# The gelu of the context slots written with a hyperbolic tangent, in a hybrid attention and PEER kernel on one core

## The chip, the cores and the metric

The kernel runs on one core of a Trainium2 chip. Five engines work side by side, each in the order of its own program, and wait for one another through semaphores: PE (TensorE, matrix products), DVE (VectorE), ACT (ScalarE, activation functions, which it evaluates from a table that has to be loaded), POOL (GpSimd, here also the issuer of the row gathers), and SP (weight loads). The metric is the device time of one launch in microseconds (us), the median of several runs.

## The reference, cut to what matters

Two streams go through two layers: 128 context tokens and 512 latent tokens. Each layer is attention of three kinds (A neighbourhood, B differential, C grouped), an output projection, and a PEER feed-forward part: each token picks 128 experts of 16,384 (8 heads, 16 each), and each expert is one neuron with an input row u and an output row v of 1024 numbers.

```python
def peer_ffn(h, wq, keys, u, v):
    ...
    g = jax.nn.softmax(sc, axis=-1)
    ...
    def one(args):
        xb, eb, gb = args
        a = jax.nn.gelu(jnp.einsum('tkd,td->tk', u[eb], xb))
        return jnp.einsum('tk,tkd->td', (a * gb.astype(a.dtype)), v[eb])
```

The gelu is the one with the hyperbolic tangent: gelu(x) = x/2 * (1 + tanh(c * (x + 0.044715 x^3))), with c = sqrt(2/pi).

## The kernel before, in words

Every engine's program is written out by hand as nested loops; nothing is reordered later. A layer has the stages `project` (20 weight windows), `attention` (40 pairs of score maps), `out_projection` (8 chunks), `norm`, `queries` (16 steps), and `experts` (4 blocks of latent tokens with 128 slots each, a slot being one expert for every token of the block).

The context tokens go their own way beside the latent ones. Their attention and their choice of experts are done in small steps that are put between the latent stream's (the generator `ctx_front`). Once the experts are chosen, 128 **context slots** a layer are worked off in small steps too, by the generators `ctx_slots` of ACT and DVE; `ROW_CALLS` says how many slots stand behind each window, pair, chunk and step. Layer 0 has 68 slots behind the last 30 pairs of attention, 23 in the output projection and 38 in the queries. Layer 1 has 28 in the projection, 60 in the 40 pairs of attention, 12 and 29. (The last call of each layer holds only the last addition.) The stage `experts` of the latent stream has no context slot in it.

One context slot s is:

- POOL gathers row s (u and v side by side, 8 KB a token) into one of three to six buffers, once the addition that last read that buffer is done (line 1910).
- DVE multiplies u by the token's row and sums into `cact_in` (line 1736, "the dot"), and signals `ctx_dot`.
- ACT applies gelu (line 1219), and multiplies by the slot's softmax weight `cweight` (line 1221), which gives `ccoef` and the signal `ctx_coef`.
- DVE adds `ccoef` times v to `csum` (line 1726, "the addition"). DVE does the addition of slot s right ahead of the dot of slot s+1.

In a pair of attention DVE takes the maxima of two score maps (line 1482, in kind A after adding the bias, line 1481), ACT takes the two exponents (line 1127), DVE the reciprocals of their sums (line 1487), and in kind B a sum of two maps (line 1493); POOL scales (line 1967), PE turns the maps and multiplies (lines 773 and 755), ACT copies out of PSUM (lines 1133 and 1142). The slots of the pair come last on ACT and on DVE. The roots of the norms are line 1086 on ACT, and line 1416 (ahead of it) and line 1418 (behind it) on DVE. In the output projection PE is line 798, DVE line 1524 and ACT the square of line 1062. In the queries ACT's copies are lines 1169 and 1173, and DVE sorts the scores (lines 1546 to 1578).

ACT holds one table of functions at a time. Where the next function is not in it, a table load (ACT_TABLE_LOAD) stands in ACT's program ahead of that instruction, put there when the kernel is built. Copy, Square and Identity are in every table that this kernel uses and never bring a load.

Of the kernel before, what the change touches and what calls it, by code (L numbers as in the profile page):

```python
# [10 lines left out]
ALU = mybir.AluOpType  # L11
ACT = mybir.ActivationFunctionType
AX_X = mybir.AxisListType.X

P = 128
D = 1024
# [21 lines left out]
SLOTS = HEADS * TOPK  # L38
# [75 lines left out]
A_MAPS = 2 * A_PAIRS  # L114
MOD_PAIR = 2
MOD_CYCLE = 5

BSUM_AT = 33
ROOT_AT = BSUM_AT + 3
# [135 lines left out]
def pair_mods(l, k):  # L255

    c, r = divmod(k - MOD_PAIR, MOD_CYCLE)
    if l + 1 == L or k < MOD_PAIR or c >= NCHUNK or r > 2:
# [4 lines left out]
def pair_chunk(l, k, r):  # L263

    c, x = divmod(k - MOD_PAIR, MOD_CYCLE)
    return c if l + 1 < L and k >= MOD_PAIR and c < NCHUNK and x == r else None
# [66 lines left out]
def ctx_root(l, what):  # L333
    return len(ROOTS) * l + ROOTS.index(what) + 1


def build(nc, a):
    with ExitStack() as ctx:
# [3 lines left out]
        def sem(name):  # L342
            return ctx.enter_context(nc.semaphore(name))
# [17 lines left out]
        def at(off, *shape):  # L361
            n = int(np.prod(shape))
            assert off + n <= WORK
            ap = work[:, off:off + n]
            names = "abcd"[:len(shape)]
            if len(shape) > 1:
                ap = ap.rearrange(f"p ({' '.join(names)}) -> p {' '.join(names)}",
                                  **{x: s for x, s in zip(names, shape)})
            return ap

        Q_AT, K_AT, H_AT, T_AT, O_AT_ = 0, 10240, 19200, 24320, 26880
        R_AT, M_AT, X_AT, TAIL = 30976, 37120, 38144, 40832

        qk = at(Q_AT, NQK, NLAT)
        vN = at(Q_AT + NQK * NLAT, LT, VW)
# [3 lines left out]
        bias = at(BIAS, 6, 896)  # L379
# [38 lines left out]
        crows = [at(x, 2 * D) for x in (R_AT, R_AT + 2 * D, R_AT + 4 * D, BIAS + 5376, BIAS, BIAS + 2 * D)]  # L418
        xrow, csum = at(X_AT, D), at(X_AT + D, D)
        cweight, cexpert = at(X_AT + 2 * D, P), at(X_AT + 2 * D + P, P).bitcast(U32)  # L420
        cact_in, cact_out, ccoef = (at(X_AT + 2 * D + (2 + i) * P, P) for i in range(3))
        assert X_AT + 2 * D + 5 * P <= TAIL

        def front_space(h_, qk_, v_, prob_, probT_, o_, keys_, scores_):
            return dict(h=at(h_, KC, P), qk=at(qk_, NQK, P), v=at(v_, VW), prob=at(prob_, KC, P),
# [7 lines left out]
        picks = [pick_space(R_AT + 1024, R_AT + 5120, TAIL + 512)] + [lat_pick] * L  # L433
# [26 lines left out]
        def col(name, i):  # L460
            return cols[:, FO[name] + i:FO[name] + i + 1]
# [70 lines left out]
        ctx_gexp = sem("ctx_gexp")  # L532
        ctx_picked = sem("ctx_picked")
        ctx_dot = sem("ctx_dot")
        ctx_gelu = sem("ctx_gelu")
        ctx_coef = sem("ctx_coef")
        ctx_added = sem("ctx_added")
        ctx_y = sem("ctx_y")
# [503 lines left out]
        def _(act):  # L1042
# [172 lines left out]
            def ctx_slots(l):  # L1215

                for s in range(SLOTS):
                    act.wait_ge(ctx_dot, SLOTS * l + s + 1)
                    act.activation(cact_out[:, s:s + 1], cact_in[:, s:s + 1], ACT.Gelu_apprx_tanh).then_inc(ctx_gelu, 1)  # L1219
                    act.wait_ge(ctx_gelu, SLOTS * l + s + 1)  # L1220
                    act.activation(ccoef[:, s:s + 1], cact_out[:, s:s + 1], ACT.Copy,  # L1221
                                   scale=cweight[:, s:s + 1]).then_inc(ctx_coef, 1)
                    yield
                yield

# [143 lines left out]
        def _(dve):  # L1369
            links, pick_links = [0], [0]  # L1370

            def link(ins):

                links[0] += 1
                ins.then_inc(dve_chain, 1)
                dve.wait_ge(dve_chain, links[0])
# [286 lines left out]
            def slot_weights(S, out, ready, count):  # L1663

                s2 = S["sel"].rearrange("p (h k) -> p h k", h=HEADS)
                g = S["gsum"][:, 0:HEADS]
                dve.wait_ge(ready, count)
                link(dve.tensor_reduce(g, s2, AX_X, ALU.add))
                link(dve.reciprocal(g, g))
                return dve.tensor_tensor(out.rearrange("p (h k) -> p h k", h=HEADS), s2,  # L1670
                                         g.unsqueeze(2).to_broadcast([P, HEADS, TOPK]), ALU.mult)
# [44 lines left out]
            def ctx_slots(l):  # L1716

                def add(s):

                    v = crows[CTX_BUF[l][0][s]][:, D:2 * D]  # L1720
                    dve.wait_ge(ctx_coef, SLOTS * l + s + 1)
                    if s == 0:
                        last = dve.tensor_scalar(csum, v, ccoef[:, 0:1], None, ALU.mult)
                    else:
                        dve.wait_ge(ctx_added, SLOTS * l + s)
                        last = dve.scalar_tensor_tensor(csum, v, ccoef[:, s:s + 1], csum, ALU.mult, ALU.add)  # L1726
                    last.then_inc(ctx_added, 1)

                for s in range(SLOTS):
                    if s:  # L1730
                        add(s - 1)
                    b = CTX_BUF[l][0][s]
                    ctx_loads[b] += 16
                    dve.wait_ge(ctx_row_in[b], ctx_loads[b])
                    u = crows[b][:, 0:D]
                    dve.scalar_tensor_tensor(u, u, 1.0, xrow, ALU.mult, ALU.mult,  # L1736
                                             accum_out=cact_in[:, s:s + 1]).then_inc(ctx_dot, 1)
                    yield
                add(SLOTS - 1)
                yield  # L1740
# [61 lines left out]
            def ctx_front(l):  # L1802
                C = spaces[l]
                if l:
                    for half in range(2):
                        ctx_add(l - 1, ("sum", l, half), 5 * KC, 4 * half)
                yield
                ctx_var(C["sd"][:, 0:P], ("sq", l, 0), D, P)
                yield
                ctx_affine(l, "norm1", 0)  # L1810
                yield
                if l == L:
                    return
                for _ in range(4):
                    yield
                ctx_var(C["cvar"], ("cn", l, 0), 64, 4 * P)
                yield
                dve.wait_ge(ctx_sd, ctx_root(l, "cn"))
                sd = C["sd"]
                link(dve.reciprocal(sd, C["cvar"]))  # L1820
                q, k = C["qk"][:, 0:3, :], C["qk"][:, 3, :]
                dve.scalar_tensor_tensor(q, q, col("qkgain", 2 * l), sd[:, 0:3 * P].rearrange("p (c t) -> p c t", t=P),
                                         ALU.mult, ALU.mult)
                dve.scalar_tensor_tensor(k, k, col("qkgain", 2 * l + 1), sd[:, 3 * P:4 * P], ALU.mult,
                                         ALU.mult).then_inc(ctx_fin, 1)
                yield
                for _ in range(4):
                    yield
                for hh in range(2):
                    ctx_top(l, "A", hh, 3)  # L1830
                yield
                ctx_share(l, "A", 6)
                yield
                yield
                ctx_top(l, "B", 0, 2)
                yield
                ctx_top(l, "B", 1, 2)
                ctx_top(l, "B", 2, 2)
                yield
                ctx_top(l, "B", 3, 2)  # L1840
                yield
                ctx_share(l, "B", 8)
                yield
                yield
                ctx_top(l, "C", 0, 3)
                yield
                ctx_top(l, "C", 1, 3)
                ctx_var(C["bvar"][:, 1, :], ("bn", l, 0), 64, 2 * P)
                yield
                ctx_share(l, "C", 6)  # L1850
                yield
                dve.wait_ge(ctx_sd, ctx_root(l, "bn"))
                link(dve.reciprocal(C["bvar"][:, 2, :], C["bvar"][:, 1, :]))
                ob = C["o"][:, 3:5, :].rearrange("p c t -> p (c t)")
                dve.scalar_tensor_tensor(ob, ob, col("subln", l), C["bvar"][:, 2, :], ALU.mult,
                                         ALU.mult).then_inc(ctx_fin, 1)
                yield
                yield
                for u in range(2):
                    yield  # L1860
                    ctx_add(l, ("out", l, u), 2 * KC, 4 * u)
                    yield
                ctx_var(C["sd"][:, 0:P], ("sq", l, 1), D, P)
                yield
                ctx_affine(l, "norm2", 3 * KC)
                yield
                for _ in range(10):
                    yield
                dve.wait_ge(kv_stored, 16 * 4 * (l + 1))
                for u in range(4):  # L1870
                    dve.wait_ge(*rd("ks", l, u))
                yield from choose(picks[l], C["scores"], cexpert, ctx_sub, ctx_chosen)
                slot_weights(picks[l], cweight, ctx_gexp, l + 1).then_inc(ctx_picked, 1)
                yield

            front = ctx_front(0)
# [229 lines left out]
```

## Time and profile before

| | |
|---|---|
| median of 3 runs | 4605.46 us (4605.34 to 4622.79) |
| profiled execution | 4594.36 us, of which the span of the trace 4592.3 us |
| ACT busy, instructions | 1430.9 us (31%), 4145 |
| DVE busy | 2843.0 us (62%) |
| PE busy | 3380.4 us (74%) |
| table loads on ACT | 202, of which 77 at line 1219 and 70 at line 1127 |

Where the stages lie in the trace, in us from its start, read from where their lines begin and end:

| stage | layer 0 | layer 1 |
|---|---|---|
| projection | up to 347 | 2510 to 2616 |
| attention | 384 to 797 | 2661 to 3017 |
| output projection | 797 to 885 | 3017 to 3092 |
| queries | 885 to 1083 | 3092 to 3260 |
| experts | 1083 to 2480 | 3260 to 4560 |

How to read it: in a timeline a row is the start, the duration, the engine, the line and the operation; in brackets stands how long the engine was idle ahead of it, and whose end ended the wait. A dot shows as two rows, the product (line 1736) and the read of the accumulator (0.08 us), whose end is the signal to ACT.

### The profile page before, as it was taken

The page shows a single profiled execution, that of the slowest core. Times are in us where ns is not written, and L with a number is a line of the kernel's source. Part 1 is how long each engine was busy: PE and PEld are TensorE (multiplying, and loading weights), DVE is VectorE, ACT ScalarE, POOL GpSimd, SP SyncE. Part 2 cuts the span into 40 slices and gives each one's busy share as a digit, 9 for nine tenths or more (in the row PEclk, how much of TensorE's full clock was granted, in tenths as well). Part 3 has the DMA queues.
Part 4 walks back from the last instruction along what each step waited for, and adds up shares of the span by engine and source line. Part 5 has one row for each costly group of instructions (what it writes and reads, how often), then busy time and mean ns, then how long its engine had stood idle before and what let it go on. Part 6 is the DMA issues. An engine that isn't in the chain of part 4 may idle for free.

```text
span 4592.3 us, 36915 instructions
## 1 busy us (share of the span) xinstructions
PE 3380.4 (74%) x11576; PEld 1653.8 (36%) x11576; DVE 2843.0 (62%) x5820; ACT 1430.9 (31%) x4145; POOL 1573.2 (34%) x1434
## 2 busy tenths in 40 slices
PE   7887555875788787887777964679677777777776
PEld 4566233332343333433222543334222322322222
DVE  1227666787655765665675776668775675674544
ACT  2213555212223322222222265732222222222222
POOL 1002444323333333333343263522343333343332
PEclk9898667888999999999999975689899999999999
DMA  7444775778999999999997765556899999999997
GB/s 256 159 164 147 294 281 203 299 258 314 396 400 408 403 399 397 398 395 415 414 413 299 250 237 184 182 178 238 312 410 416 421 413 407 420 412 416 420 415 294
DMA packets 229108, 1508.03 MB, mean 328 GB/s; under 512 B 25392, under 2 KB 27440, under 8 KB 63920
## 3 DMA queue, kind: packets, MB, share of 16 engines
q0 software_dynamic: 185504, 1353.53, 74.1%
q1 hardware_dynamic: 43408, 152.14, 9.1%
q8 instruction: 92, 1.51, 0.1%
q14 instruction: 104, 0.85, 0.0%
HBM read 1501.38 MB, written 4.19 MB: 328 GB/s over the span
## 4 chain that ended last, share of the span: by engine, by line
DMA 34%; PE 30%; DVE 20%; issue 8%; ACT 8%; POOL 1%; SPq 0%; DVEq 0%; ACTq 0%; POOLq 0%
DMA work<-expert_dram,work 32%; PE psum L858 16%; DVE work L1726 5%; DVE work L1687 5%; PE psum L886 4%; PE psum L703 3%; DVE work L1736 3%; PE psum L707 2%; ACT work L1127 2%; PE psum L798 2%; ACT work L1210 1%; DMA ring<-w_in_dram 1%; ACT work L1219 1%; ACT work L1201 1%; PE psum L812 1%
## 5 line engine op out<-in xcount | busy, mean ns | idle before, releaser
L858 PE MATMUL psum<-work 128*128 128x512 f32 x4096 | 1954.6, 623 | 650.4 <-ACT work L1210 650.2
L1687 DVE SCALAR_TENSOR_TENSOR work<-work,psum 128x1024 f32<-128x1024 f32 x1024 | 1247.9, 1220 | 1024.0 <-DMA work<-expert_dram,work 1020.8
L1928 POOL DMA_INDIRECT work<-expert_dram,work x1024 | 997.8, 974 | 1719.2 <-PE psum L858 1679.2
L858 PEld LDWEIGHTS psum<-work 128*128 128x128 f32 x4096 | 765.8, 196 | 1802.1 <-ACT work L1210 1010.6
L1201 ACT ACTIVATE work<-work 128x2 f32<-128x2 f32 x512 | 104.1, 203 | 1945.5 <-DVE work L1687 1945.2
L1910 POOL DMA_INDIRECT work<-expert_dram,work x256 | 394.9, 1542 | 626.2 <-DVE work L1726 586.9
L1726 DVE SCALAR_TENSOR_TENSOR work<-work 128x1024 f32<-128x1024 f32 x254 | 326.5, 1285 | 119.8 <-ACT work L1221 119.3
L1210 ACT ACTIVATE work<-const,work 128x128 f32<-128x128 f32 x1024 | 347.4, 386 | 0.8 <-PE psum L858 0.8
L1736 DVE SCALAR_TENSOR_TENSOR work<-work 128x1024 f32<-128x1024 f32 x256 | 312.3, 1220 | 18.4 <-DMA work<-expert_dram,work 18.2
L1967 POOL TENSOR_SCALAR work<-work,stat 128x640 f32<-128x640 f32 (+2 forms) x96 | 123.4, 1286 | 438.5 <-DVE stat L1487 433.8
L812 PE MATMUL psum<-work,ring 128*128 128x512 f32 x512 | 238.6, 622 | 24.4 <-ACT work L1080 24.4
L1204 ACT ACTIVATE work<-work 128x1 f32<-128x1 f32 x1024 | 245.7, 287 | 16.8
L1219 ACT ACTIVATE work<-work 128x1 f32<-128x1 f32 x256 | 51.8, 202 | 624.6 <-DVE work L1736 624.3
L773 PE MATMUL psum<-const,work 128*128 128x128 f32 x568 | 116.6, 349 | 167.4 <-ACT work L1133 145.6
L703 PE MATMUL psum<-work,ring 128*128 128x512 f32 x448 | 211.6, 618 | 18.9 <-ACT work L1080 13.6
L737 PE MATMUL psum<-work 32*128 32x512 f32 (+3 forms) x320 | 127.1, 883 | 123.8 <-ACT work L1127 121.8
L886 PEld LDWEIGHTS psum<-work,ring 128*128 128x128 f32 x1216 | 152.3, 204 | 30.8 <-issue 24.6
L886 PE MATMUL psum<-work,ring 128*128 128x128 f32 x1216 | 154.7, 288 | 11.4 <-DMA ring<-w_query_dram 9.7
L812 PEld LDWEIGHTS psum<-work,ring 128*128 128x128 f32 x512 | 100.6, 202 | 143.4 <-issue 140.3
L773 PEld LDWEIGHTS psum<-const,work 128*128 128x128 f32 x568 | 80.6, 176 | 198.7 <-ACT work L1133 156.4
L755 PE MATMUL psum<-work 128*64 128x128 f32 x1136 | 114.9, 371 | 47.6 <-ACT work L1142 47.4
L1127 ACT ACTIVATE work<-psum,stat 128x640 f32<-128x640 f32 (+2 forms) x160 | 119.0, 745 | 39.0 <-DVE stat L1482 37.8
(196 smaller groups left out, 3003.1 us busy)
## 6 DMA issues: line engine op xcount, KB each, us to landing
ring<-w_mod_dram SPq DMA_DIRECT2D x96, 512.0 KB, 5.0
ring<-w_in_dram SPq DMA_DIRECT2D x80, 512.0 KB, 5.1
ring<-w_query_dram SPq DMA_DIRECT2D x64, 512.0 KB, 5.5
work<-expert_dram,work POOLq DMA_INDIRECT x1280, 8.3
ring<-w_out_dram SPq DMA_DIRECT2D x32, 512.0 KB, 6.1
work<-rpb_dram POOLq DMA_DIRECT2D x2, 2688.0 KB, 12.6
xT<-xT_dram SPq DMA_DIRECT2D x1, 2560.0 KB, 11.7
work<-tables_dram POOLq DMA_DIRECT2D x2, 1024.0 KB, 5.5
```

Of the source, the lines that this page charges most:

```text
L703: last = pe.matmul(out, w[:, k, :], h[:, k, :], start=(k == 0), stop=(k == KC - 1))
L812: last = pe.matmul(psum[:, s % 2, :], w[:, k, :], h[:, k, :], start=(k == 0), stop=(k == KC - 1))
L858: last = pe.matmul(out[:, cols_], diag[:, n % NDIAG, :], rows[(SLOTS * t + s) % NBUF][:, D + 512 * half:D + 512 * half + 512], start=(s == ...
L886: last = pe.matmul(out, one, two, start=(k == 0), stop=(k == KC - 1))
L1127: act.activation(prob[:, n % NPROB, 0:w], score(k, x)[:, 0:w], ACT.Exp, bias=stat[:, 0, n % NPROB:n % NPROB + 1], accum_out=stat[:, 1, n % ...
L1204: act.activation(coef[:, s + k:s + k + 1], act_out[:, s + k:s + k + 1], ACT.Copy, scale=weight[:, t % 2, s + k:s + k + 1]).then_inc(coef_d ...
L1210: act.activation(diag[:, (n + k) % NDIAG, :], con("ident"), ACT.Copy, scale=coef[:, s + k:s + k + 1]).then_inc(diag_done, 1)
L1687: dve.scalar_tensor_tensor(u, u, 1.0, pair[0], ALU.mult, ALU.mult, accum_out=act_in[:, s:s + 1]).then_inc(dot_done, 1)
L1726: last = dve.scalar_tensor_tensor(csum, v, ccoef[:, s:s + 1], csum, ALU.mult, ALU.add)
L1736: dve.scalar_tensor_tensor(u, u, 1.0, xrow, ALU.mult, ALU.mult, accum_out=cact_in[:, s:s + 1]).then_inc(ctx_dot, 1)
L1910: pool.indirect_dma_start(crows[b], None, a[f"expert{l}"], bass.IndirectOffsetOnAxis(cexpert[:, s:s + 1], 0)).then_inc(ctx_row_in[b], 16)
L1928: pool.indirect_dma_start(rows[m % NBUF], None, a[f"expert{l}"], bass.IndirectOffsetOnAxis(expert[:, t % 2, s:s + 1], 0)).then_inc(row_in[ ...
```

## The change

The gelu of a context slot, and of it alone, is written out with Tanh, which is in the table that also holds Exp. With x the dot, DVE now gives ACT c*x (the factor 1.0 of the dot becomes `GELU_C`), and the weights are multiplied once a layer by 0.5/c. ACT then does four activations for each slot where it did two:

- line 1224: Square of `GELU_S` times c*x, which is 0.044715 x^2 (immediate scale)
- line 1225: Copy of c*x times the weight, which is weight*x/2 (scale read from SBUF, one number a partition)
- line 1227: Tanh of c*x * (0.044715 x^2) + c*x (scale and bias both read from SBUF), which waits for line 1225
- line 1230: Identity of tanh times weight*x/2 plus weight*x/2 (scale and bias both read from SBUF), which waits for line 1227

```diff
+GELU_C = math.sqrt(2.0 / math.pi)
+GELU_S = math.sqrt(0.044715) / GELU_C
...
-        cact_in, cact_out, ccoef = (at(X_AT + 2 * D + (2 + i) * P, P) for i in range(3))
-        assert X_AT + 2 * D + 5 * P <= TAIL
+        cact_in, cact_sq, chalf, ctanh, ccoef = (at(X_AT + 2 * D + (2 + i) * P, P) for i in range(5))
+        assert X_AT + 2 * D + 7 * P <= TAIL
...
                 for s in range(SLOTS):
                     act.wait_ge(ctx_dot, SLOTS * l + s + 1)
-                    act.activation(cact_out[:, s:s + 1], cact_in[:, s:s + 1], ACT.Gelu_apprx_tanh).then_inc(ctx_gelu, 1)
-                    act.wait_ge(ctx_gelu, SLOTS * l + s + 1)
-                    act.activation(ccoef[:, s:s + 1], cact_out[:, s:s + 1], ACT.Copy,
-                                   scale=cweight[:, s:s + 1]).then_inc(ctx_coef, 1)
+                    one = slice(s, s + 1)
+                    act.activation(cact_sq[:, one], cact_in[:, one], ACT.Square, scale=GELU_S)
+                    act.activation(chalf[:, one], cact_in[:, one], ACT.Copy, scale=cweight[:, one]).then_inc(ctx_half, 1)
+                    act.wait_ge(ctx_half, SLOTS * l + s + 1)
+                    act.activation(ctanh[:, one], cact_in[:, one], ACT.Tanh, bias=cact_in[:, one],
+                                   scale=cact_sq[:, one]).then_inc(ctx_tanh, 1)
+                    act.wait_ge(ctx_tanh, SLOTS * l + s + 1)
+                    act.activation(ccoef[:, one], ctanh[:, one], ACT.Identity, bias=chalf[:, one],
+                                   scale=chalf[:, one]).then_inc(ctx_coef, 1)
                     yield
...
-                    dve.scalar_tensor_tensor(u, u, 1.0, xrow, ALU.mult, ALU.mult,
+                    dve.scalar_tensor_tensor(u, u, GELU_C, xrow, ALU.mult, ALU.mult,
                                              accum_out=cact_in[:, s:s + 1]).then_inc(ctx_dot, 1)
...
-                slot_weights(picks[l], cweight, ctx_gexp, l + 1).then_inc(ctx_picked, 1)
+                link(slot_weights(picks[l], cweight, ctx_gexp, l + 1))
+                dve.tensor_scalar(cweight, cweight, 0.5 / GELU_C, None, ALU.mult).then_inc(ctx_picked, 1)
```

The change moves the table loads. On ACT, in the attention of layer 0, a pair with two context slots read before:

```order
L1219 ACT_TABLE_LOAD
L1219 ACTIVATE work<-work 128x1
L1221 ACTIVATE work<-work 128x1
L1219 ACTIVATE work<-work 128x1
L1221 ACTIVATE work<-work 128x1
L1127 ACT_TABLE_LOAD
L1127 ACTIVATE work,stat<-psum,stat 128x640
L1133 ACTIVATE work<-psum 128x128
L1127 ACTIVATE work,stat<-psum,stat 128x640
L1142 ACTIVATE work<-psum 128x384 x2
```

and reads now, in the numbering of the new file (1131, 1137 and 1146 are the old 1127, 1133 and 1142):

```order
L1224 ACTIVATE work<-work 128x1
L1225 ACTIVATE work<-work 128x1
L1227 ACTIVATE work<-work 128x1
L1230 ACTIVATE work<-work 128x1
L1224 ACTIVATE work<-work 128x1
L1225 ACTIVATE work<-work 128x1
L1227 ACTIVATE work<-work 128x1
L1230 ACTIVATE work<-work 128x1
L1131 ACTIVATE work,stat<-psum,stat 128x640
L1137 ACTIVATE work<-psum 128x128
L1131 ACTIVATE work,stat<-psum,stat 128x640
L1146 ACTIVATE work<-psum 128x384 x2
```

Both loads of the pair are gone, and each slot has two instructions more. Over the whole program there are 202 loads before and 63 now: line 1127 had 70 and its successor has 1, line 1219 had 77 and the Tanh has 9.

The second place is a root in the projection of layer 1, on ACT; before:

```order
L1098 ACTIVATE work<-psum 128x512
L1108 ACTIVATE work<-work 128x512
L1086 ACT_TABLE_LOAD
L1086 ACTIVATE work<-work 128x512
L1219 ACT_TABLE_LOAD
L1219 ACTIVATE work<-work 128x1
L1221 ACTIVATE work<-work 128x1
L1098 ACTIVATE work<-psum 128x512
```

and now (1102, 1112 and 1090 are the old 1098, 1108 and 1086):

```order
L1102 ACTIVATE work<-psum 128x512
L1112 ACTIVATE work<-work 128x512
L1090 ACT_TABLE_LOAD
L1090 ACTIVATE work<-work 128x512
L1224 ACTIVATE work<-work 128x1
L1225 ACTIVATE work<-work 128x1
L1227 ACT_TABLE_LOAD
L1227 ACTIVATE work<-work 128x1
L1230 ACTIVATE work<-work 128x1
L1102 ACTIVATE work<-psum 128x512
```

The load behind the root stood ahead of the slot's first instruction, and so ahead of its wait for the dot. Now it stands behind Square and Copy, which come behind that wait. All 9 loads at the Tanh stand like this one.

## Rows read from the trace of the kernel before

**Rows 1.** The page: busy time of the engines, and the chain that ended last.

```profile
PE 3380.4 (74%) x11576; PEld 1653.8 (36%) x11576; DVE 2843.0 (62%) x5820; ACT 1430.9 (31%) x4145; POOL 1573.2 (34%) x1434
...
DMA 34%; PE 30%; DVE 20%; issue 8%; ACT 8%; POOL 1%; SPq 0%; DVEq 0%; ACTq 0%; POOLq 0%
```

**Rows 2.** Groups of ACT's instructions: busy us, mean ns of one, idle before.

```profile
L1219 ACT ACT_TABLE_LOAD x77 | 98.8, 1283 | 1.4
L1127 ACT ACT_TABLE_LOAD x70 | 89.8, 1283 | 1.3
...
L1221 ACT ACTIVATE work<-work 128x1 f32<-128x1 f32 x256 | 75.4, 295 | 8.3
L1219 ACT ACTIVATE work<-work 128x1 f32<-128x1 f32 x256 | 51.8, 202 | 624.6 <-DVE work L1736 624.3
...
L1062 ACT ACTIVATE work<-xT 128x512 f32<-128x512 f32 x40 | 24.8, 628 | 73.8 <-DVE xT L1524 43.3 <-PE psum L662 17.3 <-DVE xT L1697 6.8
...
L1080 ACT ACTIVATE work<-work,modT 128x512 f32<-128x512 f32 x32 | 23.5, 804 | 22.9 <-DVE work L1438 22.9
```

**Rows 3.** Waits in layer 0's attention (384 to 797): us, times, longest.

```profile
DVE stat L1487 <- ACT work L1127: 66.8, 69, 1.3
...
DVE work L1726 <- ACT work L1221: 26.4, 37, 3.0
```

**Rows 4.** Timeline, one pair of kind B in layer 0.

```profile
524.60 0.20 ACT L1219 ACTIVATE work<-work 128x1 f32<-128x1 f32 x1 [2.50 <-DVE work L1736]
524.83 0.29 ACT L1221 ACTIVATE work<-work 128x1 f32<-128x1 f32 x1
525.14 1.28 ACT L1127 ACT_TABLE_LOAD   x1
526.44 0.79 ACT L1127 ACTIVATE work<-psum,stat 128x640 f32<-128x640 f32 x1
...
527.36 0.16 DVE L1487 RECIPROCAL stat<-stat 128x1 f32<-128x1 f32 x1 [1.32 <-ACT work L1127]
...
528.88 1.28 ACT L1219 ACT_TABLE_LOAD   x1
...
532.73 0.20 ACT L1219 ACTIVATE work<-work 128x1 f32<-128x1 f32 x1 [2.57 <-DVE work L1736]
...
533.29 1.28 DVE L1726 SCALAR_TENSOR_TENSOR work<-work 128x1024 f32<-128x1024 f32 x1 [0.60 <-ACT work L1221]
```

**Rows 5.** Timeline of DVE, a chunk of layer 0's output projection.

```profile
822.02 0.75 DVE L1524 SCALAR_TENSOR_TENSOR xT<-psum,modT,xT 128x512 f32<-128x512 f32 x1
822.70 1.28 DVE L1726 SCALAR_TENSOR_TENSOR work<-work 128x1024 f32<-128x1024 f32 x1
```

**Rows 6.** Waits in layer 0's output projection and queries (797 to 1083).

```profile
DVE work L1726 <- ACT work L1221: 28.9, 38, 6.5
...
DVE work L1736 <- DMA work<-expert_dram,work: 10.5, 11, 1.8
```

**Rows 7.** Busy time by stage, layer 0's output projection: PE, PEld, DVE, ACT, POOL, clock, DMA.

```profile
797.00:893.00 96.00, 73.93 (x161) 31.75 (x160) 71.95 (x90) 24.42 (x65) 35.84 (x22) 0.86 0.72 279
```

**Rows 8.** Timeline, a root in layer 1's projection.

```profile
2585.97 3.35 DVE L1418 RECIPROCAL work<-work 128x512 f32<-128x512 f32 x1 [2.94 <-ACT work L1086]
...
2590.17 1.13 PE L686 MATMUL psum<-work,const 128*128 128x512 f32 x2 [1.45 <-DVE work L1458]
```

**Rows 9.** Waits in layer 1's attention (2630 to 3006).

```profile
DVE work L1726 <- ACT work L1221: 25.7, 24, 4.7
```

**Rows 10.** Timeline, a wider pair of kind A in layer 1, and a pair of kind C.

```profile
2681.22 0.16 DVE L1487 RECIPROCAL stat<-stat 128x1 f32<-128x1 f32 x1 [0.28 <-ACT work L1127]
...
2962.78 0.82 DVE L1482 TENSOR_REDUCE stat<-psum 128x1 f32<-128x640 f32 x1 [2.14 <-PE psum L739]
```

**Rows 11.** Waits in layer 1's output projection and queries (3006 to 3256).

```profile
DVE xT L1524 <- PE psum L798: 33.7, 8, 11.2
...
DVE work L1726 <- ACT work L1221: 21.6, 19, 6.7
...
DVE work L1736 <- DMA work<-expert_dram,work: 3.8, 3, 2.1
```

More of the change, by code:

```diff
@@ L371, in build @@
         Q_AT, K_AT, H_AT, T_AT, O_AT_ = 0, 10240, 19200, 24320, 26880
-        R_AT, M_AT, X_AT, TAIL = 30976, 37120, 38144, 40832
+        R_AT, M_AT, X_AT, TAIL = 30976, 37120, 38144, 41088
         qk = at(Q_AT, NQK, NLAT)
@@ L534, in build @@
         ctx_dot = sem("ctx_dot")
-        ctx_gelu = sem("ctx_gelu")
+        ctx_half = sem("ctx_half")
+        ctx_tanh = sem("ctx_tanh")
         ctx_coef = sem("ctx_coef")
```

## The prediction, made before the changed kernel was run

> **What bounds the kernel now.** I read the page first. The chain that ended last is a third DMA, and ACT is busy for 1430.9 us of the span [rows 1], so a sum of ACT's busy time says nothing: what counts is who waits for ACT. The two expert stages, two thirds of the span, hold no context slot and keep nearly all their loads, and the change can be felt only in the other third. Second, the list of ACT's groups [rows 2] gives the prices: a table load 1.283 us, the gelu 0.202 (immediate operands), the multiplication by the weight 0.295 (one operand read from SBUF). Third, the waits by stage [rows 3, 6, 9, 11], and last the timeline of one pair [rows 4], which the rest of the attention repeats almost to 0.01 us.
>
> In that pair the reader is to see two things. The load ahead of the exponent (525.14) is in the path: the exponent starts at 526.44, and DVE stands still for 1.32 us ahead of its first reciprocal. The load ahead of the gelu (528.88) is not: ACT has nothing to do for another 2.57 us, as DVE is busy with reciprocals, the addition and the dot. And behind each dot but the last of a pair DVE waits 0.60 us for the coefficient (533.29). DVE is otherwise never idle there but for 1 us a pair for POOL. DVE with ACT's answers is the path of the attention; PE and POOL follow.
>
> **The price of a slot on ACT.** Before, from the start of the gelu: the second activation 0.23 later and 0.295 long, so 0.53. Now: Square; Copy starts 0.11 behind it (independent instructions overlap by about 0.09) and takes 0.295, end at 0.40; 0.03 for the semaphore, as between 524.60 + 0.20 and 524.83 [rows 4]; Tanh; 0.03; Identity. The last two read two operands from SBUF, which no 128x1 row shows. At 128x512 the form with two takes 804 ns and the square with none 628 [rows 2], so two operands cost 0.176, and 0.202 + 0.176 gives 0.38. The chain is 0.40 + 0.03 + 0.38 + 0.03 + 0.38 = 1.22, **0.69 more a slot**. Bounds: at 0.295 each (a second operand free) 0.52 more; at 0.47 each (0.176 on top of a one-operand form) 0.87 more.
>
> **What a removed exponent load gives back.** The exponent now starts 1.22 - 0.09 = 1.13 behind the chain's start, where it started 1.84 behind (524.60 to 526.44): **0.70 earlier**. So a pair with m slots changes by 0.69(m-1) - 0.70: it gains 0.70 with one slot, is level with two and loses 0.68 with three. The gelu's load gives nothing while it is hidden. ACT's busy time falls by 139 loads (178 us) and grows by 256 x (0.20 + 0.29 + 0.38 + 0.38 - 0.50), 192 us.
>
> **Stage by stage.**
> Layer 0, ahead of the slots: DVE multiplies the weights, one short instruction and a link; DVE's shortest rows are 0.16 [rows 4], so +0.2. In layer 1 this lies in the expert stage, hidden.
> Layer 0, attention: 68 slots in 30 pairs, 38 waited for (37 of them in [rows 3], one at the first slot). 38 x 0.69 = 26.2. The waits there sum to 26.4, and 37 x 0.60 is 22.2: in a few ACT was late. In two of them, of kind C, it was the gelu's load that made it late, and its going gives back 1.8; a third stands behind a root, whose load stays. Behind the last slot PE waits for ACT's copies, +0.7. The 29 exponents behind slots give 29 x 0.70 = 20.3. Sum +4.8.
> Layer 0, output projection: 23 slots, no exponent, so nothing is given back. DVE sets the pace, and what lies between the last dot of a chunk and the next addition is only 0.68 us [rows 5], which covered 0.53 + 0.07 and doesn't cover 1.29: this addition waits now too. 21 additions (the chunk 0 ones have cover from PE) and the root behind the last slot: 22 x 0.69 - 0.2 = +15.0.
> Layer 0, queries: of the 38 waits of [rows 6] 15 lie in the output projection, 23 here: 15.9, less 0.3 where ACT was late. The sorting between steps takes 1.6 us or more and covers the others. But DVE also waits 10.5 us in 11 dots for their rows. A row's gather starts at the third addition before, and up to two waits of 0.69 now fall between: taken one by one they swallow 8.2. Sum +7.4.
> Layer 1, projection: PE sets the pace up to the second root. Then the loop dot, ACT's copies, root, reciprocal closes, with 2.94 us of DVE's waiting for the root and PE behind DVE by 1.45 [rows 8]. The Tanh's load behind the root now comes after the dot: its chain is 1.22 + 1.30 = 2.52. Followed from root to root, the lateness is 0.3, 2.9, 4.9, 5.6 us; then PE leads again. +5.6.
> Layer 1, attention: 60 slots in 40 pairs. Of the 12 pairs of kind A six are wide; there DVE's own work on the second map covers all but 0.28 of the load [rows 10], 6 x 0.25 = 1.5. The other 6 and the 16 of kind B give 22 x 0.70 = 15.4. Kind C gives 11 x 0.70 and 0.6 more where the gelu's load made ACT late; in one pair PE is last anyway (2.14 [rows 10]). Together 25.2. Against it 20 waited additions (of the 24 in [rows 9] five belong to the projection's end, and one lies behind the window) less 0.6, and the copies at the end: 13.9. Sum -11.3.
> Layer 1, output projection and queries: PE sets the pace in the first (DVE waits 33.7 us for it, [rows 11]), and only the last chunk's two chains count, 1.4. In the queries DVE leads from the second step with slots: 12 x 0.69, less 1.6 of the 3.8 us of waits for rows: 6.7.
>
> Total 0.2 + 4.8 + 15.0 + 7.4 + 5.6 - 11.3 + 1.4 + 6.7 = **+29.8 us**. The profiled execution took 4594.36 us (span 4592.3, 2.1 around it), 11 below the median of the three runs; the sum made in it gives 4624. Added to the median: 4635. Of 0.5% (23 us) upward a difference can be told from none.
>
> **What hangs on the price.** Collecting the terms, the total is about 183 x d - 96, with d the added chain. It is zero at d = 0.52 and 23 at 0.65. The two bounds give 4605 and 4668.
>
> **Rivals.**
> *The second operand is free* (d = 0.52): the exponent loads and the waits cancel, 4605. For it: pointer reads could overlap in a 128x1 instruction; against it, the 0.176 of [rows 2] is twice the 0.093 of one operand (0.295 - 0.202). 12%.
> *PE becomes the bound in layer 0's output projection.* There PE is busy 73.93 of 96 us at a granted clock of 0.86 [rows 7], and a chunk would now take DVE 11.1 us instead of 9.1. If PE's longer pauses brought the 1.2 GHz level for the second half of the chunks, a chunk would take PE about 16 us: four chunks, +20, 4655; the dear price d = 0.87 ends near by, 4668. Against: PE is a chunk ahead there. 12%.
> *Faster: the operands cost next to nothing.* If each of the four takes 0.20, the chain is 0.77, d = 0.24: the pairs of the attention then gain 1.1 each and the total is -52, 4553. It is faster than before from d = 0.52 down, and by over 0.5% from 0.39. Against it stand the 0.295 of the Copy, which the change keeps. 4%.
> *A load holds ACT for longer than its row.* If it held ACT for twice 1.28, each exponent freed would be 1.3 us more, 67 of them: 30 - 86, 4549. Against it: in [rows 4] the load follows the activation by 0.02 us and the exponent follows the load by 0.02. 2%.
> The Trainium skill, "ScalarE: Activation LUTs", section "What ACT_TABLE_LOAD costs", counts 1283 ns for the load and about 1380 ns for a drain, 2.66 us for every switch. This trace has the 1283 and no such drain on either side; by the page the sum would come out near -62.
> *The loads don't go*, as Tanh brings its own table: the order of ACT's program shows 63. 2%: without what the exponents give back, 67 x 1.39, it would be 4728.
>
> **How the numbers follow.** The forecast has 68%, with an own range of 4615 to 4652 (d from 0.60 to 0.78). Over all cases 8 in 10 lie within 4603 to 4656. More than 0.5% slower: 78% of the forecast's share, the dear case and the loads that stay, 0.66; within 0.5%: the rest of the forecast and the free operand, 0.27; faster 0.07.
>
> **What the changed profile would show.** The waits of DVE for the coefficient at 1.29 us each in place of 0.60, and some 20 more of them, in the output projection; the first reciprocal of a pair waiting 0.62 in place of 1.32; Tanh and Identity at 0.38; ACT's busy time about 14 us up in spite of 139 fewer loads; layer 0's output projection 15 us longer and layer 1's attention 11 us shorter; the expert stages the same. The prediction is wrong if Tanh and Identity take under 0.32 or over 0.45, if the exponent doesn't come 0.70 earlier, or if a stage without exponents doesn't grow.

## The result, and the profile after

The changed kernel takes 4640.7 us (median of 8 runs, 4631.9 to 4661.3) against 4606.3 us before (8 runs): **34 us slower**, a ratio of 1.0074 with a 95% interval of 1.005 to 1.0098. The forecast was 4635, slower by 30.

The page of the profiled execution, busy time and then the chain that ended last:

```profile
PE 3403.3 (73%) x11576; PEld 1664.7 (36%) x11576; DVE 2843.0 (61%) x5822; ACT 1415.8 (30%) x4518; POOL 1566.8 (34%) x1434
...
DMA 33%; PE 29%; DVE 20%; ACT 10%; issue 7%; POOL 1%; SPq 0%; ACTq 0%; DVEq 0%; POOLq 0%
```

Against [rows 1] ACT is busy for 15 us less and the kernel is slower: ACT's share of the chain went from 8% to 10%. ACT's groups (busy us, mean ns of one, idle before and what ended it), to be read beside [rows 2]:

```profile
L1227 ACT ACTIVATE work<-work 128x1 f32<-128x1 f32 x256 | 99.0, 387 | 8.4
L1230 ACT ACTIVATE work<-work 128x1 f32<-128x1 f32 x256 | 99.0, 387 | 8.5
...
L1225 ACT ACTIVATE work<-work 128x1 f32<-128x1 f32 x256 | 71.4, 279 | 0.0
L1224 ACT ACTIVATE work<-work 128x1 f32<-128x1 f32 x256 | 51.8, 202 | 690.9 <-DVE work L1745 690.9
...
L1227 ACT ACT_TABLE_LOAD x9 | 11.5, 1283 | 0.2
```

The two operands read from SBUF cost 185 ns over the 202 of the immediate form, about twice the 93 of one. The same pair of layer 0 as in [rows 4], in the timeline (start, duration, engine, line):

```profile
528.02 0.20 ACT L1224 ACTIVATE work<-work 128x1 f32<-128x1 f32 x1 [2.50 <-DVE work L1745]
528.13 0.28 ACT L1225 ACTIVATE work<-work 128x1 f32<-128x1 f32 x1
528.44 0.39 ACT L1227 ACTIVATE work<-work 128x1 f32<-128x1 f32 x1
528.86 0.39 ACT L1230 ACTIVATE work<-work 128x1 f32<-128x1 f32 x1
529.15 0.77 ACT L1131 ACTIVATE work<-psum,stat 128x640 f32<-128x640 f32 x1
...
530.05 0.16 DVE L1496 RECIPROCAL stat<-stat 128x1 f32<-128x1 f32 x1 [0.59 <-ACT work L1131]
...
536.69 1.28 DVE L1735 SCALAR_TENSOR_TENSOR work<-work 128x1024 f32<-128x1024 f32 x1 [1.29 <-ACT work L1230]
```

The exponent starts 1.13 us behind the first activation of the chain where it started 1.84 behind; the first reciprocal waits 0.59 in place of 1.32; the addition waits 1.29 in place of 0.60. Both halves of the change are in these rows: 0.7 us given back at a pair's exponent, 0.69 taken at each addition that is waited for.

Where the time went, by stage, in us. A stage runs from the first matmul of its kind to that of the next stage (attention of layer 0 from the first load or exponent, experts from their first dot), so it is read from one row at either end. The right columns belong to the experiments below.

| stage | before | after | after, again | loads alone | chain alone | cheap operands | attention only |
|---|---|---|---|---|---|---|---|
| attention 0 | 413.2 | 418.1 | 418.9 | 380.0 | 461.1 | 399.4 | 417.8 |
| output projection 0 | 86.6 | 101.0 | 100.8 | 86.3 | 101.4 | 95.8 | 86.3 |
| queries 0 | 200.6 | 212.0 | 212.9 | 199.5 | 210.5 | 208.0 | 202.1 |
| experts 0 | 1415.0 | 1427.7 | 1425.4 | 1421.4 | 1422.8 | 1412.5 | 1413.5 |
| projection 1 | 161.4 | 165.7 | 165.3 | 159.7 | 161.2 | 165.6 | 161.2 |
| attention 1 | 356.2 | 345.6 | 345.1 | 320.1 | 398.2 | 332.9 | 345.5 |
| output projection 1 | 75.0 | 76.4 | 77.5 | 75.7 | 76.3 | 76.9 | 75.1 |
| queries 1 | 169.5 | 175.1 | 175.3 | 169.3 | 175.8 | 173.4 | 168.9 |
| experts 1 | 1330.6 | 1340.0 | 1337.5 | 1347.3 | 1325.7 | 1332.9 | 1336.6 |

The seven stages with slots sum to 1462.5 before and 1493.9 after, **+31.4**. The profiled execution after was 55 us longer than that of before (4649.83 against 4594.36); the other 24 lie in the expert stages (22) and ahead of the first slot (2), and the runs below show that these differ from run to run.

A stage without exponents, layer 0's output projection, on DVE's timeline; the first addition of a chunk waits now too, where in [rows 5] it followed line 1524 with no wait:

```profile
829.93 0.74 DVE L1533 SCALAR_TENSOR_TENSOR xT<-psum,modT,xT 128x512 f32<-128x512 f32 x1
831.31 1.28 DVE L1735 SCALAR_TENSOR_TENSOR work<-work 128x1024 f32<-128x1024 f32 x1 [0.63 <-ACT work L1230]
...
835.03 1.28 DVE L1735 SCALAR_TENSOR_TENSOR work<-work 128x1024 f32<-128x1024 f32 x1 [1.29 <-ACT work L1230]
```

### The profile page after: what moved, and what is told of

It is laid out like the page before. It is cut to its first block, busy times and chain, and to the rows that moved or that the text cites. A ratio compares the mean times of both kernels' runs of the same rounds, so it can differ in the third digit from the quotient of the medians.

```text
span 4647.8 us, 37290 instructions
## 1 busy us (share of the span) xinstructions
PE 3403.3 (73%) x11576; PEld 1664.7 (36%) x11576; DVE 2843.0 (61%) x5822; ACT 1415.8 (30%) x4518; POOL 1566.8 (34%) x1434
## 4 chain that ended last, share of the span: by engine, by line
DMA 33%; PE 29%; DVE 20%; ACT 10%; issue 7%; POOL 1%; SPq 0%; ACTq 0%; DVEq 0%; POOLq 0%
DMA work<-expert_dram,work 31%; PE psum L862 17%; DVE work L1735 5%; DVE work L1696 5%; PE psum L890 3%; PE psum L707 3%; DVE work L1745 3%; PE psum L711 2%; ACT work L1131 2%; ACT work L1227 2%; PE psum L802 1%; ACT work L1214 1%; ACT work L1230 1%; DMA ring<-w_in_dram 1%; ACT work L1224 1%
## 5 line engine op out<-in xcount | busy, mean ns | idle before, releaser
L1745 DVE SCALAR_TENSOR_TENSOR work<-work 128x1024 f32<-128x1024 f32 x256 | 312.1, 1219 | 12.0 <-DMA work<-expert_dram,work 11.9
```

The costliest lines, as they stand in the source:

```text
L1745: dve.scalar_tensor_tensor(u, u, GELU_C, xrow, ALU.mult, ALU.mult, accum_out=cact_in[:, s:s + 1]).then_inc(ctx_dot, 1)
```

## The experiments

### The two halves of the change by themselves

**Loads alone.**

```diff
-act.activation(cact_out[:, s:s + 1], cact_in[:, s:s + 1], ACT.Gelu_apprx_tanh).then_inc(ctx_gelu, 1)
+act.activation(cact_out[:, s:s + 1], cact_in[:, s:s + 1], ACT.Tanh).then_inc(ctx_gelu, 1)
```

> The loads alone. The kernel before with one word changed: the first activation of a context slot is Tanh with the operands that the gelu had (so the slot's coefficient is that of tanh, not of gelu). The chain on ACT stays at 0.53 us, the table loads fall from 202 to 63 as in the changed kernel. Theory (time = added chain times waited additions, less what the freed exponents give): nothing is added anywhere and each exponent behind a slot comes earlier, in the pairs of kinds B and C by 1.08 us (it then waits for DVE's maximum, not for ACT): layer 0's attention about 33 us shorter, layer 1's about 36, the other stages the same within 2 us, total about -69 us against before, near 4537. Rival 'busy time of ACT': 178 us of loads gone, so well over 100 us faster. Rival 'the loads were hidden': within 10 us of before. The expert stages (1414.9 and 1330.6 us in the profile of before, 1427.6 and 1340.0 in that of after) should be like those of before if the change did anything to them, and anywhere between if they differ from run to run.

Measured: 4545.0 us, ratio 0.9863 (0.9834 to 0.9892), 60 us faster. The whole was forecast at 69 us faster. The attention stages came out 33.2 and 36.1 us shorter (forecast 33 and 36), the other stages with slots within 2; the expert stages were 23 us longer in the profiled execution, of which more below. The timeline of a pair shows what sets the exponent now: it is DVE's maximum, no longer ACT.

```profile
530.73 1.55 DVE L1482 TENSOR_REDUCE stat<-psum 128x1 f32<-128x640 f32 x2
530.85 0.20 ACT L1219 ACTIVATE work<-work 128x1 f32<-128x1 f32 x1 [2.50 <-DVE work L1736]
531.09 0.29 ACT L1221 ACTIVATE work<-work 128x1 f32<-128x1 f32 x1
531.59 0.79 ACT L1127 ACTIVATE work<-psum,stat 128x640 f32<-128x640 f32 x1 [0.21 <-DVE stat L1482]
```

139 loads of 1.283 us are 178 us of ACT; the seven stages give back 71.9 of it by the table. The rest lay where ACT had nothing to do.

**Chain alone.**

```diff
-act.activation(cact_sq[:, one], cact_in[:, one], ACT.Square, scale=GELU_S)
+act.activation(cact_sq[:, one], cact_in[:, one], ACT.Gelu_apprx_tanh)
...
-act.activation(ctanh[:, one], cact_in[:, one], ACT.Tanh, bias=cact_in[:, one],
+act.activation(ctanh[:, one], cact_in[:, one], ACT.Identity, bias=cact_in[:, one],
```

> The longer chain alone. The changed kernel with gelu in the place of Square as the first activation and Identity in the place of Tanh (same operands and waits; the coefficient is not the reference's): the chain on ACT is 1.22 us as in the changed kernel, but both table loads of a pair are back, the gelu's ahead of the wait for the dot (202 loads). Theory: every waited addition 0.69 more and every exponent behind a slot 0.69 later instead of 0.70 earlier: layer 0's attention +47 us, its output projection +14 and queries +11 as in the changed kernel, layer 1's projection about +3, attention +41, the rest +7; total about +124, near 4730. With the loads-alone kernel this should bracket the changed one. Rival 'what slows the changed kernel is not the chain but something else of it': no more than the +34 of the changed kernel.

Measured: 4730.2 us, ratio 1.0276 (1.0248 to 1.0304). By stage +47.9, +14.8, +9.9, -0.2, +42.0, +1.3 and +6.3. The one stage off is layer 1's projection, forecast +3 and measured -0.2, where the changed kernel has +4.3: without the load behind the dot the longer chain costs nothing there, so all of that stage's loss in the changed kernel comes with the load that now stands behind the wait. The next experiment, with a shorter chain and the load in the same place, has +4.2 there. That load, in the changed kernel (ACT's timeline):

```profile
2630.57 0.63 ACT L1090 ACTIVATE work<-work 128x512 f32<-128x512 f32 x1
2637.74 0.20 ACT L1224 ACTIVATE work<-work 128x1 f32<-128x1 f32 x1 [6.54 <-DVE work L1745]
2637.85 0.28 ACT L1225 ACTIVATE work<-work 128x1 f32<-128x1 f32 x1
2638.15 1.28 ACT L1227 ACT_TABLE_LOAD   x1
2639.44 0.39 ACT L1227 ACTIVATE work<-work 128x1 f32<-128x1 f32 x1
```

ACT stood idle for 6.54 us, which would have covered the load five times, and the load came after it, since Square and Copy don't ask for a table.

The two halves don't add up to the whole: their stages with slots sum to -71.9 and +122.0, together +50.1, where the changed kernel has +31.4. The timeline of the loads alone shows one reason: without the longer chain the freed exponent is held up by DVE's maximum for 0.21 us, and in the changed kernel the longer chain fills that wait.

### The price of the operands

```diff
-act.activation(ctanh[:, one], cact_in[:, one], ACT.Tanh, bias=cact_in[:, one],
-               scale=cact_sq[:, one]).then_inc(ctx_tanh, 1)
+act.activation(ctanh[:, one], cact_in[:, one], ACT.Tanh).then_inc(ctx_tanh, 1)
...
-act.activation(ccoef[:, one], ctanh[:, one], ACT.Identity, bias=chalf[:, one],
-               scale=chalf[:, one]).then_inc(ctx_coef, 1)
+act.activation(ccoef[:, one], ctanh[:, one], ACT.Identity,
+               scale=chalf[:, one]).then_inc(ctx_coef, 1)
```

> The same four activations, waits and loads as the changed kernel, but Tanh takes immediate operands and Identity only a scale from SBUF (the coefficient is not the reference's). The two should fall from 0.387 to 0.20 and 0.29 us, the chain from 1.22 to 0.94, the added part d from 0.69 to 0.41, DVE's wait for a coefficient from 1.29 to about 1.01. By the line 183 x d - 96 of the prediction, raised by 4 for the row waits that it got wrong, that is -17 us against before, near 4590, and 50 us faster than the changed kernel: the price of the operands decides the sign. Rival 'two instructions more a slot cost, whatever their operands': within 10 us of the changed kernel's 4641.

Measured: 4597.7 us, ratio 0.9983 (0.9967 to 0.9998), 43 us faster than the changed kernel with the same number of instructions, waits and loads. Tanh took 203 ns and Identity 294, and DVE's waits for a coefficient 1.02 us. The stages with slots sum to 1452.0, -10.5 against before. The prediction's line as it stood gives -21 at d = 0.41, and -17 with the 4 us that were added to it after the result, so it overstates the gain by 10.5 us, or 6.5. The sign turns with what the same four instructions read, though the gain is small (the interval only just leaves 1 out); 0.41 of the 0.69 us more a slot are there with the cheap operands too.

### Where the slots lie

The Tanh form only in attention; elsewhere the two old activations, and for them 1.0 in the dot and the plain weights:

```diff
+TANH_SLOTS = ((0, 68), (28, 88))
...
+                    if not TANH_SLOTS[l][0] <= s < TANH_SLOTS[l][1]:
+                        act.activation(ctanh[:, one], cact_in[:, one], ACT.Gelu_apprx_tanh).then_inc(ctx_half, 1)
+                        act.wait_ge(ctx_half, SLOTS * l + s + 1)
+                        act.activation(ccoef[:, one], ctanh[:, one], ACT.Copy,
+                                       scale=cweight[:, one]).then_inc(ctx_coef, 1)
+                        yield
+                        continue
```

> The Tanh form only for the slots that lie in attention (68 of layer 0, 60 of layer 1), the gelu as before in the projection, output projection and queries; computes the reference. 68 loads. Theory: the stages without exponents go back to what they were before (86.6, 200.6, 161.4, 75.0, 169.5 us for output projection and queries of layer 0, projection, output projection and queries of layer 1), attention of layer 0 stays at +5 and that of layer 1 at -11 as in the changed kernel; total about -6 against before, near 4600. Rival 'the tanh form pays off where there are exponents': both attention stages shorter.

Measured: 4598.7 us, ratio 0.9985 (0.9969 to 1.0002), no difference that can be told. The attention stages are those of the changed kernel (+4.6 and -10.7), the others are back within 1.5 us. The rival, that both attention stages would gain, falls: with 2.27 slots a pair layer 0 loses, with 1.5 layer 1 gains.

### Taking away the wait instead of the load

If the sign hangs on DVE waiting for the chain, it must turn once something lies between a slot's dot and its addition. The addition is put one slot later wherever four to six row buffers are in use; POOL's rule for what is free follows.

```diff
+LAG = [[2 if p in "AO" else 1 for p in "PAOQ" for n in ROW_CALLS[l][p] for _ in range(n)] for l in range(L)]
+def ctx_added_by(l, calls):
+    return SLOTS if calls > SLOTS else max(calls - LAG[l][calls - 1], 0) if calls else 0
...
-                    if s:
-                        add(s - 1)
+                    for x in range(ctx_added_by(l, s), ctx_added_by(l, s + 1)):
+                        add(x)
...
-                add(SLOTS - 1)
+                for x in range(ctx_added_by(l, SLOTS), SLOTS):
+                    add(x)
...
-                    if s > calls + NBUF - 1 or (before[s] is not None and before[s] > calls - 2):
+                    if s > calls + NBUF - 1 or (before[s] is not None and before[s] >= ctx_added_by(l, calls)):
```

**With the gelu as before:**

> The kernel before (gelu, 202 loads) with the addition of a slot put one slot later on DVE wherever 4 to 6 row buffers are in use (attention and output projection), so that a dot lies between a slot's dot and its addition; computes the reference. Theory: the waits of 0.60 us there vanish, 38 + 15 + 20 of them, about -44 us: layer 0's attention -23, its output projection -9, layer 1's attention -12; near 4562. Rival 'the rows are late then': a buffer is free one slot later, and DVE's waits for rows grow by as much.

**With the Tanh form:**

> The changed kernel with the same later addition. Theory: the longer chain is now hidden behind the next addition and dot wherever it was waited for in attention and output projection, and only the freed exponents are left of the change there: against before layer 0's attention -43, layer 1's -37, layer 0's output projection -8; projection and queries, which keep the old order, +4, +11.5 and +5.6 as in the changed kernel; total about -66, near 4540. So against its own partner without the Tanh form the change would be about 22 us faster where it was 34 slower: the sign of the change hangs on who waits for the chain. Rival 'the Tanh form costs wherever it is': d_tanh slower than d_gelu by about 34.

**With the Tanh form in attention only:**

> Both put together: the later addition, and the Tanh form only in the slots of attention; computes the reference. Theory: -43 and -37 in the attention stages, -9 in layer 0's output projection, the others as before; about -88, near 4518, the fastest of all. Rival: as soon as DVE no longer waits, PE or POOL sets the pace in attention, and the gain stays under 50.

| | us | ratio to before (95%) | attention 0 | output 0 | queries 0 | projection 1 | attention 1 | queries 1 |
|---|---|---|---|---|---|---|---|---|
| before | 4608.6 | | 413.2 | 86.6 | 200.6 | 161.4 | 356.2 | 169.5 |
| later addition, gelu | 4564.1 | 0.9919 (0.9894 to 0.9943) | 387.4 | 81.6 | 200.0 | 159.7 | 349.1 | 168.5 |
| later addition, Tanh | 4549.2 | 0.9890 (0.9852 to 0.9928) | 367.9 | 83.1 | 212.5 | 165.3 | 324.9 | 176.7 |
| later addition, Tanh in attention | 4527.5 | 0.9833 (0.9805 to 0.9862) | 368.7 | 80.9 | 201.1 | 161.3 | 324.2 | 167.5 |

With the wait gone the same change of form makes attention 19.5 and 24.2 us shorter, where it was +4.9 and -10.6 with the wait there. Over the stages with slots Tanh everywhere is 14.2 us better than its partner (forecast 22); with the wait it was 31.4 worse. The intervals of the two total times overlap (their medians are 15 us apart), so that the sign turned is shown by the stages and not by the total alone. The version with both is the fastest, 81 us below before by the medians (forecast 88, and the rival that PE or POOL would keep the gain under 50 falls), and better than both kernels of this case.

The waits in layer 0's attention (384 to 753) of the kernel with the later addition and Tanh:

```profile
DVE stat L1502 <- ACT work L1137: 46.2, 68, 0.8
...
DVE work L1751 <- DMA work<-expert_dram,work: 5.2, 3, 2.7
DVE work L1741 <- ACT work L1236: 0.8, 1, 0.8
```

In the changed kernel the same stage reads (386 to 804):

```profile
DVE work L1735 <- ACT work L1230: 50.2, 37, 3.6
DVE stat L1496 <- ACT work L1131: 46.3, 68, 0.8
...
DVE work L1745 <- DMA work<-expert_dram,work: 2.7, 1, 2.7
```

37 waits for the coefficient, 50.2 us, are one of 0.8. The gelu version fell short of its forecast where the rows came late, as the rival had it, but only by little: waits for rows of 3.8 us in layer 0's output projection and 5.4 us in layer 1's attention, where there had been none, against forecasts of -9 and -12 and measured -5.0 and -7.1. The two Tanh versions fell short in the same places: with Tanh everywhere layer 0's output projection came out at -3.5 and layer 1's attention at -31.3, against forecasts of -8 and -37, with 4.0 and 5.0 us of waits for rows.

### Is the longer expert stage part of the change?

> The changed kernel once more, for its stages. If the longer expert stages of its first profile (1427.6 and 1340.0 us, against 1414.9 and 1330.6 before) belong to the change, they come again; if they differ from run to run, the stages with slots should agree with the first profile within 2 us each and the expert stages need not.

One execution, 4644.9 us. The stages with slots agree with the first profile within 1.1 us each, and the expert stages within 2.5 (1425.4 and 1337.5): they came again. Over all twelve profiled executions the two expert stages together lie between 2745 and 2769 us: 2745.6 before, 2767.7 and 2762.9 after, but also 2768.7 with the loads alone, 2765.3 in the fastest version and 2751.0 in the last one below, which has the changed kernel's slots. The kernels that compute the reference (the later additions and Tanh in attention among them) do the same work in these stages; those with another coefficient or with small windows can send them to other rows. The later addition with Tanh everywhere, which does compute the reference, has 2749.5. So a spread of 20 us there is seen between kernels that differ only in their slots. The medians point the same way: they lie 34 us apart, and the stages with slots account for 31.4 and, in the second profile, 33.4 of it. How much of the first comparison's 22 us hangs on the changed kernel can't be told from one profile of before.

### The one term that missed: the queries of layer 0

```diff
-sp.dma_start(ring[:, n % RING], weights[what][l, i]).then_inc(landed[n % RING], 16)
+part = slice(0, 1) if what == "wq" and l == 0 else slice(0, KC)
+sp.dma_start(ring[:, n % RING, part], weights[what][l, i][:, part]).then_inc(landed[n % RING], 16)
```

**With the gelu as before:**

> For the one term that missed, the queries of layer 0 (forecast +7.4 us, measured +11.5 and +12.3). The kernel before, in which the 16 query windows of layer 0 load an eighth of their weights (64 KB in place of 512; the rest of the products uses what the ring held, so the latent stream's choice of experts is another), so that hardly a weight transfer runs beside the row gathers of this stage. Theory A (a collision of a weight window with a gather makes the late rows): DVE's waits for rows in this stage, 9.6 to 12.8 us in the five profiles with the gelu form there, fall to about 8 or below, the stage is 197 to 199 us instead of 200.6. Theory B (the waits are the gathers' own latency): they stay at 10 to 12. The other stages with slots as before within 2 us.

**In the changed kernel:**

> The same small query windows of layer 0 in the changed kernel. Theory A: without collisions the two longer chains between a gather and its dot swallow what waits there are, DVE's waits for rows fall from 6.4 to under 3 us, and the stage is 7 to 9 us longer than q_gelu's, as the prediction had it. Theory B: the waits for rows stay near 6 and the stage is still 11 to 12 us longer than q_gelu's; then it was wrong to take the waits one by one as if a gather started at the same time as before, and collisions have no part in it.

Measured, one execution each, the waits of DVE in the stage: gelu, then the changed kernel.

```profile
DVE work L1727 <- ACT work L1222: 20.4, 23, 6.6
...
DVE work L1737 <- DMA work<-expert_dram,work: 4.0, 7, 1.3
```

```profile
DVE work L1736 <- ACT work L1231: 36.0, 23, 7.5
...
DVE work L1746 <- DMA work<-expert_dram,work: 0.8, 1, 0.8
```

The waits for rows fall from 10.5 to 4.0 and from 6.4 to 0.8 us. So theory A is right in what makes most rows late: the transfer of a weight window beside the gather. Its numbers for the stage were wrong: with the gelu it is 194.3 us where 197 to 199 were expected, and in the changed kernel 205.7, 11.4 apart and not 7 to 9, because with the small windows there is little left to swallow (3.2 us of 4.0). Theory B had that number, and had the waits wrong.

## Why the prediction was right, and where it was not

The total, forecast at +29.8, is +34 by the medians and +31.4 by the stages. That the second lies so near is in part luck: one term missed by +4.0 and the others together by -2.2, and these partly cancel. The mechanism, exponents that come earlier against additions that wait longer, is what the experiments show.

- **The chain.** 1.22 us and 0.69 more a slot: 0.387 + 0.387, and the rows of the pair above give 1.23 from start to end. The two-operand price from the 128x512 rows, 0.38, held at 128x1.
- **The exponent.** 0.70 earlier: 0.71 by the timelines, confirmed by the halves: -33.2 and -36.1 us for the loads alone, +47.9 and +42.0 for the chain alone. The prediction says that DVE is otherwise idle only for POOL in this pair; it also waits 0.78 us for ACT ahead of the second reciprocal, before and after alike, so nothing hung on it.
- **Layer 0, attention**: +4.8 forecast, +4.9 and +5.7 measured. **Output projection**: +15.0, measured +14.4 and +14.2. The first addition of a chunk waits 0.63 where 0.69 was taken. The waits for the coefficient in this stage are 22, where they were 15: 7 more, and not the "some 20 more" that the prediction looked for; the sum was right, as the 15 old ones grew by 0.69 each.
- **Layer 1, projection**: +5.6, measured +4.3 and +3.9, by the mechanism forecast (the load behind the dot). **Attention**: -11.3, measured -10.6 and -11.1. **Output projection**: +1.4, measured +1.4 and +2.5; **queries**: +6.7, measured +5.6 and +5.8.
- **Layer 0, queries**: +7.4, measured +11.4 and +12.3. This term was mis-sized. Its 23 waits for the coefficient grew by 16.1 us (19.9 to 36.0; 15.6 were forecast), but the waits for rows swallowed only 4.1 of the 8.2: they fell from 10.5 to 6.4 (to 7.5 in the second profile). The prediction took each old wait away by itself and did not ask whether new ones come. They do: matched slot by slot, 3.6 of the 6.4 us lie at dots that waited before, and 2.8 at three dots that did not (5.4 and 2.1 in the second profile). A dot that had its row in time before waits now:

```profile
953.32 0.33 SPq L621 DMA_DIRECT2D ring<-w_query_dram  x1
953.35 1.68 POOL L1920 DMA_INDIRECT work<-expert_dram,work  x1 [2.04 <-DVE work L1735]
...
961.93 1.23 DVE L1745 SCALAR_TENSOR_TENSOR work<-work 128x1024 f32<-128x1024 f32 x1 [1.21 <-DMA work<-expert_dram,work]
```

The gather and a weight window are issued together, and the row's dot starts 8.6 us later; in the profile of before the gather for the same dot went out at 929.51, the window at 931.66, and the dot started at 936.14 without a wait. In the second profile of the changed kernel the same dot waits 2.10 us; with the small windows its gather goes out at 952.52 and the dot starts at 959.80 without a wait. So the late rows, this one among them, come with the weight windows. Why 1.3 us less of the old waits was swallowed than the prediction took is open.
- **ACT's busy time** was forecast to rise by 14 us and fell by 15. The sum of durations was right to 2 us (321 for the four groups against 127 for the two, less 178 of loads, is +16), but instructions that follow one another without a wait overlap by about 0.1 us, and busy time counts that once. Square and Copy overlap in all 256 slots (24.0 us in sum), Identity and what follows it in 107 of them (9.6 us); before, the Copy overlapped with its follower in 35 (3.3 us). Nothing hung on this number.
- **The rivals.** The free second operand is out (387 ns). The cheap-operand line (183 x d - 96) was tried at d = 0.41: it gives -21, measured -10.5. (By the same line the lower bound d = 0.60 is 4619, and not the 4615 of the range.) That a load would hold ACT longer than its row is out: the loads alone gave what rows of 1.28 us give, to 1 us a stage, and no drain shows, as the rows said against the rule of the Trainium skill that the prediction named ("ScalarE: Activation LUTs", "What ACT_TABLE_LOAD costs"). By that rule the loads alone would have been worth over 90 us more, an estimate from the page's 1380 ns and the 67 exponents freed. PE did not become the bound of the output projection: forecast without it +15.0, measured +14.4. The expert stages, forecast the same, were 22 us longer in the profiled execution, which is dealt with above.

## What to carry to other kernels

Price an edit of a small chain by who stands still for it, not by the engine's busy time: here 178 us of table loads were worth 72, and 0.69 us on a chain that DVE waited for over 130 times cost 122. A table load stands ahead of the first instruction that needs its table; put that instruction ahead of the wait, or the load that an idle engine would have hidden comes behind it. And before making a waited chain cheaper, see if the waiting engine has other work to put in between: one addition moved by one slot brought 45 us, and the same change of form, which had cost 31 over the stages with slots, gave 14 there.

## What the runs showed of the hardware

- Two operands read from SBUF in a 128x1 activation: 387 ns; one: 279 to 295; none: 202. Tanh, Identity, Copy, Square and gelu follow the operands, not the function (Tanh with immediates 203, Identity with a scale alone 294).
- A one-operand activation that follows another without a wait is 279 ns long where it is 295 behind a semaphore.
- The gathers' lateness beside a weight window: waits for rows in one stage of 10.5 and 6.4 us with windows of 512 KB, 4.0 and 0.8 with 64 KB.
- The two expert stages, at a DMA share near 0.98, differ by up to 22 us (0.8%) between executions that do the same work in them (2745.6 to 2767.7).
